# Five modulation items in a row, and the input x first in the load queue of a decoder-block kernel on eight cores

## The edit

The three `a` items that stood behind the first `at` item move up next to the two ahead of `mv0`, and VectorE sums one of them before its first copy of the product's results and two right after it. The places get another order, and one place of 8 KB (at 191.125) is offered a second time, from the end of the scores ("heads") to the `ml` block; small buffers that stood there move elsewhere. x is loaded first in SyncE's queue, in two transfers of 1 MB with rows of 8 KB, and the constants go through ScalarE's queue.

```diff
-a a ga ga ga ga gb v0 v0 gb a a mv0 mv0 mv1 mv1 gb at a a a """ + " ".join(ORDER[nth("at", 1):])).split():
+a a ga ga ga ga gb v0 v0 gb a a a a a mv0 mv0 mv1 mv1 gb at """ + " ".join(ORDER[nth("at", 1):])).split():
...
+LATE_SUMS = [nth("qa", 2), nth("mo", 0) - 0.7, nth("mo", 0) - 0.4] + [nth("gb", 0) - f for f in (0.7, 0.5, 0.3)] + [
+    nth("v0", 0) - 0.6, nth("v0", 0) - 0.4]
...
-    return nth("qb", 1) if a == NB else nth("mo", 0) if a < NB + 3 else nth("gb", 0) if a < NB + 5 else nth("mv0", 0)
+    return LATE_SUMS[a - NB]
...
-        (80, -1, "free", nth("gb", 0)), (191.125, -1, "early", nth("qb", 0)), (160.125, nth("gb", 0), "mscores", nth("gb", 3)),
+        (80, -1, "free", nth("gb", 0)), (191.125, -1, "early", nth("qb", 0)), (160.125, nth("v0", 0) - 0.2, "mscores", nth("gb", 3)),
+        (191.125, nth("mo", 0) - 0.5, "heads", nth("ml", 0)),
...
-        (144.125, nth("mo", 0), "scores", nth("gb", 1)), (152.125, nth("qb", 2), "k0_norm", nth("gb", 1)),
-        (128.0625, END["ga"], "g0", NP + 2), (80, END["v0"], "v0", NP + 2),
+        (144.125, nth("mo", 0) - 0.5, "scores", nth("gb", 1)), (152.125, nth("qb", 2), "k0_norm", nth("gb", 1)),
+        (128.0625, nth("gb", 0) - 0.1, "g0", NP + 2), (80, END["v0"], "v0", NP + 2),
...
-    pT1 = at("pT1", 193.125, [P, 2, P])
-    pT2 = at("pT2", 194.125, [OWN, 2, P])
-    sqj = at("sqj", 193.125, [P, MLH // 2, DV])
-    sigA = at("sigA", 195.125, [P, DC, OWN])
+    pT1 = at("pT1", 174.125, [P, 2, P])
+    pT2 = at("pT2", 175.125, [OWN, 2, P])
+    sqj = at("sqj", 172.125, [P, MLH // 2, DV])
+    sigA = at("sigA", 187.125, [P, DC, OWN])
...
-            sp.dma_start(cst[:], cst_in).then_inc(cst_landed, 16)
-            for d in range(0, DC, 2):
-                sp.dma_start(xT[:, d:d + 2, :], xT_in[:, d:d + 2, :]).then_inc(x_landed[d // 2], 16)
+            for m in range(2):
+                half = slice(m * DC // 2, (m + 1) * DC // 2)
+                sp.dma_start(xT[:, half, :], xT_in[:, half, :]).then_inc(x_landed[m], 16)
...
-                    elif event == "scores":
+                    elif event in ("scores", "heads"):
                         sp.wait_ge(scores_done, 1)
...
+            act.dma_start(cst[:], cst_in).then_inc(cst_landed, 16)
             act.dma_start(oh[:], oh_in).then_inc(oh_landed, 16)
...
-                act.wait_ge(x_landed[e], 16)
+                act.wait_ge(x_landed[e // 2], 16)
...
             norm(1)
+            taken_back(act, "heads")
             gate("gb", sigB)
...
             copy_block("ga")
-            late_sum(NB + 3)
-            late_sum(NB + 4)
+            for a in range(NB + 3, NB + 6):
+                late_sum(a)
...
             g_copy(0)
+            for a in range(NB + 6, NA):
+                late_sum(a)
             for j in range(TT):
...
-            for a in range(NB + 5, NA):
-                late_sum(a)
             g_copy(1)
```

More of the change, by code:

```diff
@@ L386, in block_kernel @@
         cst_landed = sem("cst_landed")
-        x_landed = [sem(f"x{i}_landed") for i in range(DC // 2)]
+        x_landed = [sem(f"x{i}_landed") for i in range(2)]
         oh_landed = sem("oh_landed")
```

## The program it belongs to

```python
ada = silu(c) @ w_ada + b_ada                   # "modulation", 1024 x 6144 weights
shift1, scale1, gate1, shift2, scale2, gate2 = split(ada, 6)
u = rms_norm(x, norm1_g) * (1 + scale1) + shift1
aq, ak, av, mq, mk, mv, mo, mi, mf, gates = split(u @ w_in)
att = dilated_attention(rms_norm(aq), rms_norm(ak), av, rel_bias)   # 3 groups, merged by their sums
h = rms_norm(mlstm(conv_silu(mq), conv_silu(mk), mv, mi, mf)) * sigmoid(mo)
y = (sigmoid(g_A) * (att @ w_att_out) + sigmoid(g_B) * (h @ w_ml_out)) @ w_out
x = x + gate1 * y
u2 = rms_norm(x, norm2_g) * (1 + scale2) + shift2
x = x + gate2 * (square(relu(u2 @ w_ff1)) @ w_ff2)
```

## Where the time went without the edit

| | before |
|---|---|
| time, median of 3 | 351.08 us |
| profiled execution | 351.18 us |
| its slowest core's span | 349.5 us |
| TensorE busy | 321.3 us (92%) |
| VectorE busy | 154.8 us (44%) |
| ScalarE busy | 91.3 us (26%) |
| SyncE's DMA queue | 112.20 MB, 95.8% of 16 DMA engines' span |
| DMA, mean of the span | 323 GB/s |
| late sums on VectorE (L965) | 7, mean 2393 ns, 16.7 us |
| idle VectorE before them, for loads | 4.4 us |

### One profiled run, no edit

How to read it: one execution, slowest core, us unless ns; L and a number is a source line. 1 busy time by engine, 2 the same in 40 slices (tenths; PEclk the granted TensorE clock), 3 DMA queues, 4 the chain that set the end, 5 groups by cost and what they waited for, 6 DMA issues and landing times.

```text
span 349.5 us, 4617 instructions; the slowest of 8 cores (346.7 to 349.5 us)
## 1 busy us (share of the span) xinstructions
PE 321.3 (92%) x1899; PEld 191.4 (55%) x1899; DVE 154.8 (44%) x273; ACT 91.3 (26%) x176; POOL 12.1 (3%) x13
## 2 busy tenths in 40 slices
PE   5969999999999999989999899999997999995756
PEld 0437787776667933474359679984336533321212
DVE  4344647774998663369544366133133111100002
ACT  2551324323365732352330511111301100000000
POOL 0100000200000030005000000000000000000000
PEclk9996999999999999999999998999998799999998
DMA  7999999999999999999999699999999999999993
GB/s 191 316 321 346 344 339 348 283 360 319 327 348 343 339 348 339 341 350 330 339 324 317 220 309 345 334 349 332 342 353 349 337 354 313 313 342 347 336 292 134
DMA packets 17225, 112.81 MB, mean 323 GB/s; under 512 B 2183, under 2 KB 2823, under 8 KB 4276
## 3 DMA queue, kind: packets, MB, share of 16 engines
q1 hardware_dynamic: 16992, 112.20, 95.8%
q10 hardware_dynamic: 212, 0.32, 0.4%
HBM read 112.18 MB, written 0.33 MB: 322 GB/s over the span
## 4 chain that ended last, share of the span: by engine, by line
PE 72%; DMA 23%; ACT 2%; DVE 1%; issue 1%; SPq 1%; ACTq 0%; DVEq 0%
DMA wraw<-in_stream 23%; PE ps L1387 17%; PE ps L1337 11%; PE ps L1338 10%; PE ps L1339 10%; PE ps L1439 3%; PE ps L1323 2%; PE ps L1299 2%; PE ps L1575 2%; PE ps L1450 1%; PE ps L1409 1%; PE ps L1647 1%; PE ps L1533 1%; PE ps L1420 1%; PE ps L1605 1%
## 5 line engine op out<-in xcount | busy, mean ns | idle before, releaser
L1337 PE MATMUL ps<-uhi,wparts 128*128 128x512 f32 (+1 forms) x96 | 36.8, 384 | 3.1 <-DVE ulo L945 3.1
L974 DVE COPY ybuf<-ps 128x512 f32<-128x512 f32 x13 | 9.0, 692 | 66.8 <-PE ps L1387 65.3
L1387 PE MATMUL ps<-wraw,ust 128*64 128x512 f32 x160 | 37.0, 596 | 0.0
L1338 PE MATMUL ps<-ulo,wparts 128*128 128x512 f32 (+1 forms) x96 | 34.7, 362 | 0.0
L1339 PE MATMUL ps<-uhi,wparts 128*128 128x512 f32 (+1 forms) x96 | 34.7, 361 | 0.0
L1387 PE MATMUL ps<-wraw,hdn 128*64 128x512 f32 x112 | 27.0, 615 | 8.2 <-DMA wraw<-in_stream 8.2
L1387 PE MATMUL ps<-wraw,u 128*64 128x512 f32 x128 | 30.4, 612 | 2.7 <-DMA wraw<-in_stream 2.7
L896 DVE TENSOR_TENSOR wparts<-wraw,wparts 128x512 fp32r<-128x512 f32 x40 | 28.2, 732 | 6.3 <-ACT wparts L670 6.1
L670 ACT CAST wparts<-wraw 128x512 fp32r<-128x512 f32 x40 | 23.2, 618 | 24.3 <-DMA wraw<-in_stream 12.3
L1337 PEld LDWEIGHTS ps<-uhi,wparts 128*128 128x128 f32 x96 | 18.4, 192 | 14.6 <-issue 11.4
L1387 PEld LDWEIGHTS ps<-wraw,ust 128*64 128x64 f32 x160 | 11.5, 136 | 19.9 <-issue 19.9
(11 more groups left out here) (291 smaller groups left out, 505.8 us busy)
## 6 DMA issues: line engine op xcount, KB each, us to landing
wraw<-in_stream SPq DMA_DIRECT2D x101, 1024.0 KB, 19.8
xT<-in_xT SPq DMA_DIRECT2D x4, 512.0 KB, 8.0
wraw<-in_stream SPq DMA_DIRECT2D x4, 512.0 KB, 32.3
wraw<-in_stream SPq DMA_DIRECT2D x1, 768.0 KB, 26.8
stage<-toeplitz_rows SPq DMA_DIRECT2D x4, 96.0 KB, 21.0
wraw<-in_stream SPq DMA_DIRECT2D x1, 256.0 KB, 24.7
out_own<-obuf SPq DMA_DIRECT2D x2, 128.0 KB, 1.8
cst<-in_cst SPq DMA_DIRECT2D x1, 230.0 KB, 3.9
```

What stands on the lines that cost most here:

```text
L974: V.tensor_copy(ybuf[:, e % 2, :], ps[:, BANKS[b], :]).then_inc(y_copied, 1)
L1337: T.matmul(o, ah, bh, start=start, stop=False)
L1338: T.matmul(o, ah, bl, start=False, stop=False)
L1387: last = T.matmul(ps[side * OWN:(side + 1) * OWN, BANKS[b], :], st[:, row if k0 is None else k0 + k, :], wraw[q][:, c0:c0 + PN], start=row ...
```

## On the chip

New time over old: 1.0087, so slower.

The changed kernel takes 353.93 us (median of 7 runs, 352.93 to 355.5) where the kernel before took 351.08 us (7 runs). The ratio is 1.0087, with a 95% interval of 1.006 to 1.0114: it is slower by about 3 us. Every ratio is estimated from all executions in the faster of two states, and not from the two medians, so it can differ from the ratio of the medians by up to 0.003. The profiled execution took 352.93 us, and its slowest core's span is 351.2 us.

What follows compares the result with a forecast made beforehand. The load stream was taken to set the end, provided TensorE could follow. From 351.1 us, -3.1 us for one extra item before the queue's wait and -1.0 us at the start gave 347.0 us, with 345.4 to 349.6 holding it 8 times in 10.

Steps and rivals of the forecast that it cites:

- What bounds the kernel: Whole kernel: the load stream sets the end; 112.20 MB queued, engines full at 339 GB/s in 225 to 300 us.
- The start, -1.0 us: First 12 us: x's 2 MB in 8 KB rows nears 339 GB/s, moving first item and TensorE's start earlier; 1.0 us saved.
- The slower case that I named, about 353 us: VectorE's earlier sums wait for items, TensorE slips, constants behind x delay first norm; about 353 us; slower by over 0.5%: 0.07.
- The other half of that case: Sums ahead of the mLSTM weights on VectorE wait for unlanded items; TensorE and freeing of places slip by more than the gap.
- The closed hole, -3.1 us: Loads at 190 to 200 us: the place offered twice lets one more 1 MB item issue before the wait; -3.1 us.
- The second stand of the queue: Queue's 11.5 us wait before about 227 us: little left in flight behind it, so only the one extra item was counted.

## Afterwards

### Why the prediction was wrong

The forecast was 347.0 us, as the sum of -3.1 us from a closed hole in the loads (the stretch of 190 to 200 us, in which the load queue had nothing to send) and -1.0 us from a faster x. Measured were 353.93 us against 351.08 us. The main cause is that the new order of the first transfers brought the table `oh`, which TensorE's first instructions need, at 11.3 us instead of 4.3 us, so that TensorE ran some 7 us late. With `oh` alone put ahead of x, the ratio to the kernel before fell from 1.0087 to 0.9969.

- **What bounds the kernel: only partly right.** I said that the load stream sets the end. The traces fit that: on the slowest cores the last weight item landed whole at 346.5 us (345.0 before), 4.7 us (4.5) ahead of the end. But an item is carried in 16 parts by 16 DMA engines, and what counts is the landing of its last part, in places that TensorE must free in time. I read a mean over 16 DMA engines as if it were one engine.
- **The start, -1.0 us: this step failed, and it is the main cause.** I counted only bytes and row length, took the start's transfers for a block that gets faster as a whole, and let TensorE start earlier with it. The loads of the first 16 us rose from 244 to 267 GB/s on the slowest cores, but as a mean of the 8 cores only from 251 to 258 GB/s, worth about 0.3 us and not 1.0. And in TensorE's fixed order everything stands behind the instructions that need `oh` (182 KB). In the kernel before `oh` was the first transfer on ScalarE's queue, issued at 0.8 us ahead of x at 1.25 us, and landed at 4.3 us. In the changed one x is issued at 0.8 us, and `oh` at 1.25 us behind the constants, and it landed at 11.3 us. TensorE ran 6.8 us late up to 200 us and beyond, and the loads stood for places: their share was 0.80 in 75 to 105 us, where it was 0.99. By 140 us 1.0 items fewer had landed whole (38.5 against 39.5), about 3.1 us of loads, and by 330 us still 0.6. With `oh` alone put ahead of x, the ratio was 0.9969 (0.9932 to 1.0007); with x in four transfers, `oh` at 8.6 us and the constants at 5.0 us, it was 1.0018 (0.9984 to 1.0051); with only the first transfers changed and the rest of the kernel as before, 1.012 (1.0086 to 1.0155). These three ran on one chip, and the 1.0087 is from another comparison. That the late `oh` costs the time is shown by these; between 1.012 and 1, or 1.0087 and 0.9969, it is about 4 us. The way from there, over places that came free late to the hole in the loads, is read from the traces.
- **The slower case that I named, about 353 us, was near by luck.** It named another transfer: the constants behind x were to delay the first norm. They landed at 8.6 us instead of 4.7 us, and what VectorE makes of them was ready at 9.8 us, 6 us before TensorE was done with `oh`, so in the changed kernel they were not what TensorE waited for. Whether they would hold TensorE up if `oh` were early is not shown: with `oh` moved ahead of x they were early too (4.8 us). The other half of that case was VectorE waiting for items in its earlier sums. In the changed kernel it idled 0.4 us ahead of them, where it had idled 4.6 us. With the new order of items and sums and the old start it idled 5.6 us, and TensorE's first block behind the sums still came only 0.4 us later than in the kernel before (195.3 against 194.9 us, means of the cores).
- **The closed hole, -3.1 us: the mechanism was right, the worth was not.** The places were offered in time and the stretch of 190 to 200 us ran with a DMA share of 1.00 instead of 0.65. Yet the new order of items and places with the start of before gained nothing that can be told from noise: 0.9988 (0.9957 to 1.002). First, the 3.5 us were those of the slowest core; the mean of the 8 cores lost 1.6 us in 185 to 225 us. Second, in the kernel before, the share in the hole was not zero at once. On the slowest core it fell in steps and stayed at 0.05 in 193 to 195 us, which is about one engine of 16:

```profile
190.00:193.00 3.00, 3.00 (x27) 3.00 (x27) 0.69 (x1) 0.00 (x0) 0.00 (x0) 1.00 0.57 210
193.00:195.00 2.00, 2.00 (x13) 0.74 (x11) 0.69 (x1) 1.10 (x2) 0.00 (x0) 1.00 0.05 20
```

  I read this so: the slowest engine worked nearly through it while the others waited for it, and behind it all started level. The parts of an item landed over 4.8 us ahead of the hole and over 2.1 us behind it. Counted by last parts, 12.65 items landed from 185 to 225 us in the kernel before with the hole, 12.63 in the changed kernel and, on another chip, 12.46 with the new order of items and the old start, both without it. Where the engines were level ahead of the hole (1.9 us, in the old order with the new start), it was not free: 11.54, for a hole of 3.2 us as a mean of the cores. So in the changed kernel, whose engines had come level in the hole at 75 to 105 us, closing the later one may have been worth something: from 140 to 330 us 61.05 items landed whole, against 60.65 before, about 1.2 us. That is an estimate from two traces. With the new order and the old start no such hole was left, the spread went on to 8.9 us near the end, and the fast engines idled there instead.
- **The second stand of the queue, waiting for a place until about 227 us,** did not matter as a bound. I expected little in flight behind it. In the changed kernel that stand lasted 20.6 us, and the DMA share on the slowest core stayed at 0.98 or more in every 5 us from 215 to 235 us.

The Trainium skill, "DMA: Bandwidth & Descriptors", says in its section on queues, rings and completion order that each DMA engine takes turns between queues by whole packets of several descriptors, typically some 9 to 17. The trace is in line with turns larger than a row: the order of landing was x's first half, the constants, `oh`, x's second half, and halving x's transfers at equal row length brought `oh` from 11.3 to 8.6 us. The Trainium skill, "DMA: Bandwidth & Descriptors", in its part on the iDMA fabric, remarks that a bulk load runs at the pace of its slowest engine, and marks the explanation around that remark as unconfirmed. The counts above are in line with the remark for this kernel: in the 40 us around the hole, parts for 12.0 items landed in the kernel before and for 12.7 in the changed one, and whole items were the same.

What stays open: why one or more of the 16 engines fall behind (the records don't name the engine); how much of the wide spread is due to the chip on which the kernels without any hole ran; and whether `oh` was held up by x on the other queue alone or also by the constants ahead of it on its own, as both landed earlier when x's transfers were halved.

### What to carry to other kernels

A small transfer that the first instruction of a busy engine needs goes ahead of every large one: issued behind the constants and beside 2 MB of x, 182 KB cost 7 us of TensorE's start and about 4 us of the kernel's time. Before a hole in the DMA share is worth closing, look at it on every core, and ask for which of the 16 engines it is a hole: if the share fades in steps and ends at one sixteenth, the slowest engine may have none, and only the landing of last parts counts. When an order of transfers is changed, list what each engine's first instruction waits for, and not only the bytes.

### What I had not expected of the hardware

- The 16 parts of a 1 MB item drifted apart in a queue that never ran dry: 2.9 us (30 to 70 us), 5.2 us (140 to 185 us), 6.9 us (205 to 230 us), 8.9 us (280 to 330 us) with the new order of items and the old start. Running dry once brought them back to 1.5 to 2.1 us, and the drift is not steady: in the changed kernel, whose loads paused only at 75 to 105 us, they still lay 2.8 us apart at 280 to 330 us.
- A stop until the last part has landed cost the slowest engine about 3.1 us as a mean of the cores (2.2 to 3.9 us), where in the kernel before the same hole with a refill issued some 2 us earlier (193.09 us, with the last part at 195.1 us, on the slowest core) cost little.
- x split by partitions into four transfers of 64 rows each, with the same bytes and row length, slowed the start: 188 GB/s in the first 16 us, against 247 GB/s in two transfers of 128 rows on the same chip (means of the cores).
